# Splitting, reordering and alternating the matmuls of six chunks in the last gated feed-forward network

### What is the reference?

```python
def swiglu(h, w_gate, w_up, w_down):
    return (jax.nn.silu(h @ w_gate) * (h @ w_up)) @ w_down
...
        h = rmsnorm(x, norm_ffn[layer]) * (1 + sc_f) + sh_f
        x = x + g_f * swiglu(h, ffn_w_gate[layer], ffn_w_up[layer], ffn_w_down[layer])
    return rmsnorm(x, final_norm)
```

### What does the change do?

In the gate and up groups of six chunks of the last network the matmuls are issued in another form. `FORM_OF` maps a group to its form; all other groups keep the old one.

- "halves", chunks 2 and 3: each matmul of 512 moving columns becomes two of 256 columns, in the same bank, with the same stationary operand, loaded for each of the two. 384 matmuls become 768.
- "moving", chunks 4 and 5: the passes go high by high, low by high, high by low; before they went high by high, high by low, low by high. The number is the same.
- "banks", chunks 7 and 8: a new function `both_unit` takes for each pass first t = 0 and then t = 1, so that the bank changes with every matmul and two neighbouring matmuls have the same moving operand. The number is the same; both token halves end with the last unit's last two matmuls.

```diff
+FORM_OF = {gate_group(1, c) + w: form for form, cs in (("halves", (2, 3)), ("moving", (4, 5)), ("banks", (7, 8)))
+           for c in cs for w in range(2)}
...
+                    hi, lo = whi[v % HIGH][:, k, :], wlo[:, v % RAW, k, :]
+                    if form == "halves":
+                        a, b = slice(0, S), slice(S, COLS)
+                        nc.tensor.matmul(to[:, a], high, hi[:, a], start=begin, stop=False, skip_group_check=True)
+                        nc.tensor.matmul(to[:, b], high, hi[:, b], start=False, stop=False, skip_group_check=True)
+                        nc.tensor.matmul(to[:, a], high, lo[:, a], start=False, stop=False, skip_group_check=True)
+                        nc.tensor.matmul(to[:, b], high, lo[:, b], start=False, stop=False, skip_group_check=True)
+                        nc.tensor.matmul(to[:, a], low, hi[:, a], start=False, stop=end, skip_group_check=True)
+                        ins = nc.tensor.matmul(to[:, b], low, hi[:, b], start=False, stop=end, skip_group_check=True)
+                    elif form == "moving":
+                        nc.tensor.matmul(to, high, hi, start=begin, stop=False, skip_group_check=on)
+                        nc.tensor.matmul(to, low, hi, start=False, stop=False, skip_group_check=on)
+                        ins = nc.tensor.matmul(to, high, lo, start=False, stop=end, skip_group_check=on)
+                    else:
...
+            def both_unit(u, g, n, nu, of):
+
+                if n == 0:
+                    begin(g, 0)
+                    begin(g, 1)
+                for half in range(2):
+                    v = 2 * u + half
+                    pe.wait_ge(lo_ready, v + 1)
+                    for k in range(2):
+                        first = n == 0 and half == 0 and k == 0
+                        last = n == nu - 1 and half == 1 and k == 1
+                        q = 4 * n + 2 * half + k
+                        for part in range(3):
+                            w = wlo[:, v % RAW, k, :] if part == 1 else whi[v % HIGH][:, k, :]
+                            for t in range(2):
+                                at = (S if part == 2 else 0) + P * t
+                                ins = nc.tensor.matmul(ps[:, acc_bank(g, t), :], of[:, q, at:at + P], w,
+                                                       start=first and part == 0, stop=last and part == 2)
+                                if last and part == 2:
+                                    ins.then_inc(acc_done[t], 1)
+                    if not (n == nu - 1 and half == 1):
+                        ins.then_inc(piece_used, 1)
...
             def unit(u, g, n, nu, of, ready=None, value=None, k0=None):
+                if FORM_OF.get(g) == "banks":
+                    both_unit(u, g, n, nu, of)
+                    return
```

More of the change, by code:

```diff
@@ L1354, in half_unit @@
                 to = ps[:, acc_bank(g, t), :]
+                form = FORM_OF.get(g)
                 if t == 0:
@@ L1361, in half_unit @@
                     end = last and half == 1 and k == 1
-                    nc.tensor.matmul(to, high, whi[v % HIGH][:, k, :], start=begin, stop=False, skip_group_check=on)
-                    nc.tensor.matmul(to, high, wlo[:, v % RAW, k, :], start=False, stop=False, skip_group_check=on)
-                    ins = nc.tensor.matmul(to, low, whi[v % HIGH][:, k, :], start=False, stop=end, skip_group_check=on)
+                    hi, lo = whi[v % HIGH][:, k, :], wlo[:, v % RAW, k, :]
[12 more added lines that the diff above has]
+                    else:
+                        nc.tensor.matmul(to, high, hi, start=begin, stop=False, skip_group_check=on)
+                        nc.tensor.matmul(to, high, lo, start=False, stop=False, skip_group_check=on)
+                        ins = nc.tensor.matmul(to, low, hi, start=False, stop=end, skip_group_check=on)
                 if last and half == 1:
```

### Where does the old version spend its time?

The page is one execution under the profiler, slowest core; times in us unless marked ns, Lnnn a source line. Parts: engine busy times, 40 slices in busy tenths (PEclk is TensorE's granted clock), DMA queues, the critical chain, the costliest instruction groups (busy, mean ns, idle before and its releaser), DMA issues.

```text
span 2276.0 us, 26711 instructions
## 1 busy us (share of the span) xinstructions
PE 2219.5 (98%) x10108; PEld 1840.2 (81%) x10108; DVE 1629.0 (72%) x1648; ACT 1146.5 (50%) x1521; POOL 102.9 (5%) x71
## 2 busy tenths in 40 slices
PE   3999999999999999999999999999999999999998
PEld 2888888788888888888878888887888888888887
DVE  5888889888887777777788777878654454545455
ACT  4688774577544334434464444446444433344443
POOL 0003201000000100000100000010000010000010
PEclk9999999999999999999999999999999999999999
DMA  9999889899898888888978888888766666666664
GB/s 335 358 364 351 276 267 330 315 342 328 304 312 294 297 301 301 289 294 287 311 259 286 293 294 289 291 290 283 227 194 189 190 193 195 194 180 195 191 190 143
DMA packets 286031, 615.89 MB, mean 271 GB/s; under 512 B 19792, under 2 KB 20176, under 8 KB 285520
## 3 DMA queue, kind: packets, MB, share of 16 engines
q1 hardware_dynamic: 284464, 613.50, 80.4%
q10 hardware_dynamic: 1440, 0.69, 0.1%
HBM read 612.02 MB, written 2.10 MB: 270 GB/s over the span
## 4 chain that ended last, share of the span: by engine, by line
PE 96%; DVE 3%; DMA 1%; issue 0%; ACT 0%; ACTq 0%; DVEq 0%; SPq 0%
PE ps L1362 31%; PE ps L1364 30%; PE ps L1363 30%; PE ps L1444 2%; DVE acc L943 1%; DMA ada<-ada_w 1%; PE ps L1413 1%; DVE wlo L915 0%; DVE hf L1023 0%; DVE h L1012 0%; PE ps L1583 0%; PE ps L1539 0%; DVE h L1010 0%; ACT hf L642 0%; PE ps L1428 0%
## 5 line engine op out<-in xcount | busy, mean ns | idle before, releaser
L915 DVE TENSOR_TENSOR wlo<-raw,whi 128x1024 fp32r<-128x1024 f32 x776 | 938.0, 1236 | 287.0 <-ACT whi L568 285.4
L568 ACT ACTIVATE whi<-raw 128x1024 fp32r<-128x1024 f32 x776 | 804.9, 1058 | 612.2 <-PE ps L1364 458.5
L1362 PE MATMUL ps<-whi,h 128*128 128x512 f32 x2144 | 842.4, 393 | 13.7 <-DVE h L1012 11.1
L1364 PE MATMUL ps<-whi,h 128*128 128x512 f32 x2144 | 835.7, 390 | 0.0
L1363 PE MATMUL ps<-wlo,h 128*128 128x512 f32 x2144 | 835.3, 390 | 0.0
L943 DVE SCALAR_TENSOR_TENSOR acc<-ada,cact,acc 128x1024 f32<-128x1024 f32 x368 | 482.3, 1311 | 21.4 <-DMA ada<-ada_w 8.8
L1362 PEld LDWEIGHTS ps<-whi,h 128*128 128x128 f32 x2144 | 403.0, 188 | 100.3 <-DVE h L1012 14.6
L1364 PEld LDWEIGHTS ps<-whi,h 128*128 128x128 f32 x2144 | 402.8, 188 | 84.8
L1363 PEld LDWEIGHTS ps<-wlo,h 128*128 128x128 f32 x2144 | 403.2, 188 | 82.1
L1362 PE MATMUL ps<-whi,act 128*128 128x512 f32 x704 | 275.0, 391 | 0.0
L1364 PE MATMUL ps<-whi,act 128*128 128x512 f32 x704 | 274.0, 389 | 0.0
(11 more groups left out here) (131 smaller groups left out, 968.9 us busy)
## 6 DMA issues: line engine op xcount, KB each, us to landing
ada<-ada_w SPq DMA_DIRECT2D x384, 512.0 KB, 6.6
raw<-ff_gate SPq DMA_DIRECT2D x176, 512.0 KB, 4.6
raw<-ff_up SPq DMA_DIRECT2D x176, 512.0 KB, 4.5
raw<-ff_down SPq DMA_DIRECT2D x176, 512.0 KB, 4.6
raw<-conv_in SPq DMA_DIRECT2D x96, 512.0 KB, 5.2
raw<-w_in SPq DMA_DIRECT2D x88, 512.0 KB, 5.7
raw<-w_out SPq DMA_DIRECT2D x32, 512.0 KB, 6.0
raw<-conv_out SPq DMA_DIRECT2D x32, 512.0 KB, 5.5
```

Source lines behind the costliest of these rows:

```text
L568: nc.scalar.activation(whi[v % HIGH][:, :, :], raw[:, v % RAW], ACT.Copy).then_inc(hi_ready, 1)
L915: nc.vector.tensor_tensor(wlo[:, v % RAW], raw[:, v % RAW], whi[v % HIGH][:, :, :].bitcast(F32), ALU.subtract).then_inc(lo_ready, 1)
L1362: nc.tensor.matmul(to, high, whi[v % HIGH][:, k, :], start=begin, stop=False, skip_group_check=on)
L1364: ins = nc.tensor.matmul(to, low, whi[v % HIGH][:, k, :], start=False, stop=end, skip_group_check=on)
```

### What were the times without the change?

| what | value |
|---|---|
| median of 3 runs | 2279.14 us (2277.49 to 2279.44) |
| span of the profiled execution, first to last instruction | 2276.0 us |
| PE busy | 2219.5 us, 98% |
| PEld busy | 1840.2 us, 81% |
| DVE busy | 1629.0 us, 72% |
| ACT busy | 1146.5 us, 50% |
| matmuls in lines 1362 to 1364 | 9312 |

### Faster or slower?

The kernel needs nearly the same time, 0.22% more.

The change makes the kernel slower, by 0.22%: 2283.43 us (median of 12 runs, 2282.87 to 2286.1) against 2278.45 us (12 runs, 2277.49 to 2279.73), ratio 1.0022 with a 95% interval of 1.0014 to 1.0029. The forecast was 5.1 us more; it is 4.98 between the medians and 2281.1 - 2276.0 = 5.1 between the profiled spans.

What follows compares the result with a forecast made beforehand. PE was taken as the bound, through matmul count times distance between starts. Halves added 5.1 us, reorderings 0: 2276.0 + 5.1 = 2281.1 us of span, plus 3.1 to the runs' median, 2284.3 us; range 2277.7 to 2292.

Steps and rivals of the forecast that it cites:

- What bounds: Last network: PE is busy throughout, so time is the number of matmuls times the distance between starts, 0.2267 us.
- Halves: Chunks 2 and 3: two matmuls of 256 columns cost 0.0133 us more than one of 512, +5.1 us; chance 0.57.
- the leftover: 0.0133 us of each 512-column fp32r matmul beyond one clock a column; claimed fixed for each pair of load and matmul.
- The row that I leaned on: At 248 us, 512 columns 0.2325 us apart, 0.006 more at equal width; taken as evidence against growth with columns alone.
- the floor at 0.112 us: Chunks 2 and 3: no pair with a full load can take less; two are 0.2236 us, gaining at most 1.2 us.
- the upper end: Chunks 2 and 3: a half at 0.120 us, from a fixed cost per pair, rather than 0.112.
- The bounds from above: Chunks 2 and 3: a half at 0.19 us if streaming slowed loads, +59 us; 0.2187 without overlap, +81 us.
- Moving and banks: Chunks 4, 5 and 7, 8: reordered passes and alternating banks, 384 matmuls each, as many as before, cost 0.
- a cover of 5.3 us: Chunks 7 and 8, gate group's end: slack before PE needs the next piece; eviction 0.6 us later takes from it, costing nothing.
- Free halves: Chunks 2 and 3: rival, leftover grows with columns or halves reach the load's floor; 2279.1 or 2277.9 us, chance 0.27.

Runs made afterwards that it cites:

- the curve: fp32r matmuls of one width throughout each of ten chunks, 128 to 480 columns, each with its full load: 2318.67 us in its one run.
- the bf16 run: All three passes in bf16 in five chunks, varying column width, an extra load, or operands with elements side by side: 2276.28 us in its one run.
- the last version: Kernel before, with high-activation by low-weight passes in bf16, grouped so the type changes once in 12 matmuls: 2268.79 us, ratio 0.9957.

### Why was the prediction right?

**What bounds.** That chunks of the last network are bound by the distance between starts on PE alone held: PE is busy for the whole stretch in each table above.

**Halves.** The term was 384 x 0.0133 = 5.1 us, with 0.120 us a half. Measured: 0.120 us and 5.0 us, and 24.6 to 25.5 us for five times as many, where 25.6 follows. The reason I gave has two parts, and they fared differently. That the leftover does not grow with the columns is shown by the curve, for fp32r with the full load. That it belongs to a pair of load and matmul in general, because a load runs beside the columns, is not borne out: bf16 with a step has no fixed part, and with a smaller load the leftover does not shrink with it, but grew at 512 columns and was 7 or 13 ns at 256. Whether the 13.3 ns go with the matmul or with its load is not shown either, since every fp32r matmul here has its own load. The row that I leaned on, 0.2325 us at 512 columns, did not bear on the question: it shows that distances vary at equal width (as do the 0.230 us with a smaller load), not how they go with the width. With the floor at 0.112 us a half had to cost 0.112 to 0.120 us if loads kept up, and the choice of the upper end had no row of before for it. The number came out to 0.1 us; the choice was luck.

**The bounds.** The floor of 0.112 us from below is a real one for fp32r, reached at every width from 128 to 240. My "no pair with a full load can be under 0.112 us" was too wide: bf16 pairs with a load of 128 columns stood 0.057 us apart. The bounds from above (0.19 or 0.22 us a half) were not approached: loads of 128 fp32r columns keep up beside fp32r streaming at 0.112 us.

**Moving and banks.** Both at 0, as the even distances of the earlier trace rows said; the run with five chunks of each gives -0.15 us between the medians, with an interval of about 2.2 us to either side. The later eviction under a cover of 5.3 us was right in size too (4.7 us should have been left of it, and 4.9 were).

**The rivals.** Free halves needed growth with the columns, and the bf16 run shows that this mechanism exists on the chip, in another type: with bf16 operands read at a step, halves would have been free (113.3 x 2 = 226.7). The Trainium skill (page "TensorE: Matmul & The Clock Gate", section "Wait — 56ns, not 53.3ns?") gives N/2.4 + about 2.5 ns, 215.8 ns for 512 columns. The trace agrees for bf16 side by side at that one width (215.8 ns), and not for fp32r (226.7).

**Open.** What an fp32r matmul spends its 13.3 ns on; why 448 and 480 columns stand 3 ns above the line; why a smaller stationary operand makes 512 columns 3 to 5 ns dearer, and halves 0.113 us for one stretch and 0.120 for the next; why the order of the last version spreads fp32r matmuls to 229.8 ns; and why a change of type costs 11 to 16 ns where it comes at every matmul or two and about 6 where it comes once in 12.

### What carries over to other kernels?

Where PE is bound by the distance between starts, count the matmuls before their columns: here each fp32r matmul with its own full load cost about 13.3 ns beside one clock a column, and none less than 0.112 us, so the full 512 columns were the cheapest way. The other order of passes and the alternation of banks cost nothing, but that is no rule for every order: in the last version the fp32r matmuls stood 3 ns farther apart. Agreement at a single size does not show that two costs have one cause: change the size before a mechanism is believed. Read a mean from the rows of its own stretch, and look at the distances themselves before a difference is put down to the one event that was counted.

### What did the hardware show unexpectedly?

- bf16 moving elements with a step of four bytes cost 0.443 ns a column (57, 113, 227 ns for 128, 256, 512), side by side 216 ns for 512. The step of the stationary operand does not matter (225.9 ns with it side by side and the moving one stepped).
- One more bf16 load before each matmul of 512 columns costs nothing (226.7 ns with it and without).
- A change between fp32r and bf16 costs 11 ns (stepped bf16) to 16 ns (side by side) where two changes fall on three matmuls, and about 6 ns where one falls on 12. The bf16 load at such a change starts 0.23 us after the matmul before it, not with it.
- The same fp32r matmuls of 256 columns with a load of 64 stood 0.113 us apart before eight transposes and 0.120 us behind them, at the same granted clock.
